# Reordering the start of the mLSTM stage, and taking the context's sum of squares on GpSimd

**Trace summary.** One profiled execution on the slowest core, in us unless ns is written; L12 is line 12 of the kernel. 1 busy time (PEld: TensorE's weight loads), 2 busy tenths in 40 slices (PEclk: granted clock), 3 DMA queues, 4 the chain that ended last, 5 costly groups with the idle time before them and its releaser, 6 DMA issues.

```text
span 3401.5 us, 49617 instructions
## 1 busy us (share of the span) xinstructions
PE 3332.3 (98%) x17286; PEld 2748.5 (81%) x17286; DVE 1626.1 (48%) x2523; ACT 1220.5 (36%) x1977; POOL 1797.0 (53%) x2004
## 2 busy tenths in 40 slices
PE   8999999999999999999999999999999999999998
PEld 6778888888768888888888778888888788778887
DVE  4533257788643238778746445211212754442113
ACT  4433343233434233333434553321212434533222
POOL 5325568887434558888365223433334464246555
PEclk9999999999999999999899999999999999999999
DMA  4212345454312335554243112212212442133323
GB/s 171 83 48 93 99 139 183 167 173 140 109 59 68 94 98 186 175 179 172 100 128 91 51 48 96 63 62 63 65 61 66 123 116 75 62 108 108 99 93 105
DMA packets 105271, 358.48 MB, mean 105 GB/s; under 512 B 11872, under 2 KB 20320, under 8 KB 103200
## 3 DMA queue, kind: packets, MB, share of 16 engines
q1 hardware_dynamic: 70560, 257.13, 23.4%
q10 hardware_dynamic: 34560, 99.30, 9.0%
HBM read 336.79 MB, written 8.59 MB: 102 GB/s over the span
## 4 chain that ended last, share of the span: by engine, by line
PE 66%; POOL 15%; issue 13%; DVE 3%; ACT 2%; DMA 1%; ACTq 0%; POOLq 0%; DVEq 0%; SPq 0%
POOL w_lo L576 15%; PE ps L1019 9%; PE ps L1020 9%; PE ps L1021 9%; PE ps L670 4%; PE ps L672 4%; PE ps L671 4%; PE ps L1127 3%; PE ps L1128 3%; PE ps L1129 3%; PE ps L925 2%; PE ps L927 2%; PE ps L926 2%; PE ps L1438 1%; PE ps L1278 1%
## 5 line engine op out<-in xcount | busy, mean ns | idle before, releaser
L576 POOL TENSOR_TENSOR w_lo<-w_raw,w_hi 128x256 fp32r<-128x256 f32 x1904 | 1690.7, 920 | 1554.6 <-ACT w_hi L1486 1541.3
L1486 ACT ACTIVATE w_hi<-w_raw 128x1024 fp32r<-128x1024 f32 x472 | 498.9, 1057 | 752.8 <-PE ps L1021 336.1
L670 PE MATMUL ps<-h_hi,w_hi 128*128 128x512 f32 x944 | 373.1, 395 | 0.0
L671 PE MATMUL ps<-h_lo,w_hi 128*128 128x512 f32 x944 | 368.5, 390 | 0.0
L672 PE MATMUL ps<-h_hi,w_lo 128*128 128x512 f32 x944 | 368.4, 390 | 0.0
L2329 DVE SCALAR_TENSOR_TENSOR ada_junk<-ada_w,c_silu 128x1024 f32<-128x1024 f32 x192 | 318.6, 1659 | 3.3
L1127 PE MATMUL ps<-c_hi,w_hi 128*128 128x512 f32 (+1 forms) x832 | 300.2, 361 | 6.5 <-DVE c_lo L2518 3.7
L1128 PE MATMUL ps<-c_lo,w_hi 128*128 128x512 f32 (+1 forms) x832 | 287.9, 346 | 0.0
L1129 PE MATMUL ps<-c_hi,w_lo 128*128 128x512 f32 (+1 forms) x832 | 287.5, 346 | 0.0
L1019 PE MATMUL ps<-c_hi,w_hi 128*128 128x512 f32 (+1 forms) x768 | 274.0, 357 | 2.5 <-DVE c_lo L2518 2.5
L1020 PE MATMUL ps<-c_lo,w_hi 128*128 128x512 f32 (+1 forms) x768 | 274.0, 357 | 0.0
(11 more groups left out here) (380 smaller groups left out, 6095.3 us busy)
## 6 DMA issues: line engine op xcount, KB each, us to landing
w_raw<-in_w SPq DMA_DIRECT2D x476, 512.0 KB, 3.5
ada_w<-in_ada ACTq DMA_DIRECT2D x96, 512.0 KB, 3.6
zs<-stage ACTq DMA_DIRECT2D x52, 128.0 KB, 2.1
m_row<-m_spill ACTq DMA_DIRECT2D x16, 384.0 KB, 5.4
wq_row<-wq_spill ACTq DMA_DIRECT2D x16, 384.0 KB, 5.6
x_spill<-x ACTq DMA_DIRECT2D x2, 2048.0 KB, 6.7
zs_m<-zm ACTq DMA_DIRECT2D x32, 128.0 KB, 2.6
bias<-in_rpb ACTq DMA_DIRECT2D x8, 512.0 KB, 4.1
```

The costliest lines, as they stand in the source:

```text
L576: last = nc.gpsimd.tensor_tensor(w_lo[:, j, c], w_raw[:, j % RAW, c], w_hi[:, j, c].bitcast(F), ALU.subtract)
L670: nc.tensor.matmul(bank, w_hi[:, j, w], rhs_hi[:, k, :], start=(k == 0), stop=False)
L671: nc.tensor.matmul(bank, w_hi[:, j, w], rhs_lo[:, k, :], start=False, stop=False)
L1486: nc.scalar.activation(w_hi[:, j, :], w_raw[:, j % RAW, :], ACT.Copy).then_inc(hi_ready, 1)
```

**Old kernel.**

| | value |
|---|---|
| time, median of 3 | 3403.29 us (3400.63 to 3403.89) |
| profiled execution | 3403.29 us, span 3401.5 us |
| TensorE busy | 3332.3 us (98%) |
| VectorE, ScalarE, GpSimd busy | 1626.1 (48%), 1220.5 (36%), 1797.0 us (53%) |
| TensorE's wait for `wv` before `mlstm_additions`, both layers | 3.1 us |
| TensorE's wait for the states before `mlstm_scores` | 4.2 us, then 2.0 us |
| mean granted clock, 1705 to 1715 us and 2720 to 2730 us | 0.89, 0.84 |

**Computes.**

```python
def rmsnorm_2(x, g):
    x32 = x.astype(jnp.float32)
    y = x32 * lax.rsqrt(jnp.mean(x32 * x32, axis=-1, keepdims=True) + EPS)
    return (y * g.astype(jnp.float32)).astype(x.dtype)
...
    def step(carry, xs):                     # mlstm_scan, both directions
        C, n, m = carry
        qc, kc, vc, ic, fc = xs
        b = jnp.cumsum(fc, axis=-1)
        d_intra = jnp.where(causal, b[..., :, None] - b[..., None, :] + ic[..., None, :], -jnp.inf)
        d_prev = b + m[..., None]
        m_t = jnp.maximum(d_prev, jnp.max(d_intra, axis=-1))
        w_intra = jnp.exp(d_intra - m_t[..., None])
        w_prev = jnp.exp(d_prev - m_t)
        s = jnp.einsum('bhtd,bhsd->bhts', qc, kc) * w_intra
        num = w_prev[..., None] * jnp.einsum('bhtd,bhde->bhte', qc, C) + jnp.einsum('bhts,bhse->bhte', s, vc)
        qn = w_prev * jnp.einsum('bhtd,bhd->bht', qc, n) + jnp.sum(s, axis=-1)
        h = num / jnp.maximum(jnp.abs(qn), jnp.exp(-m_t))[..., None]
        ...
        w_s = jnp.exp(d_end - m_new[..., None])
        C = w_c[..., None, None] * C + jnp.einsum('bhs,bhsd,bhse->bhde', w_s, kc, vc)
        ...
# second_block
    for l in range(DEPTH):
        h = rmsnorm_2(x, norm1_g[l]) * (1.0 + sc1) + sh1
        hc = rmsnorm_2(xc, norm1_g[l]) * (1.0 + sc1c) + sh1c
        y, yc = token_mixers(h @ w_in[l], hc @ w_in[l], ...)
        ...
```

**Patch.** The context's squares and their sum move from ScalarE and DVE to GpSimd: eight squares and seven additions of 128x256, put between the chunks' `lower` in the last sixteen chunks of the first model. On GpSimd `seen(0)` now comes before `values(0)`, and a wait for `qw_ready` is gone. TensorE transposes the gate columns before tile v1, not inside it. ScalarE reads the columns after the loads for the first slots are issued, and takes tile v1 (`take(5)`) after `weights(0)`. DVE forms the first weighted queries after tile v1, not before the states.

```diff
--- before.py
+++ after.py
@@ -326,8 +326,7 @@
     yn_lo = [sb(f"yn_lo{h}", at + 3 * KB, [ALL], R) for h, at in enumerate(YN)]
     u2_hi = sb("u2_hi", DYN, [KT, ALL], R)
     u2_lo = sb("u2_lo", DYN + 24 * KB, [KT, ALL], R)
-    sq_c = sb("sq_c", U + 24 * KB, [KT, CTX])
-    ctx_sum = sb("ctx_sum", U + 16 * KB, [CTX])
+    sq_c = sb("sq_c", U + 24 * KB, [2, CTX])
     diag_f = sb("diag_f", WV, [TT, P])
     x_spill = nc.dram_tensor("x_spill", [P, KT, SEQ], F, kind="Internal").ap()
     cx_spill = nc.dram_tensor("cx_spill", [P, KT, CTX], F, kind="Internal").ap()
@@ -389,7 +388,6 @@
 
         cx_loaded, c2_loaded, xf_done, spilled, reloaded = sem("cx_loaded"), sem("c2_loaded"), sem("xf_done"), sem("spilled"), sem("reloaded")
         mod_ready, gain_ready = sem("mod_ready"), sem("gain_ready")
-        sq_c_ready = sem("sq_c_ready")
         sq_c_added, sq_c_used, both_a, both_v, diag_c_ready, rb_c_ready = \
             sem("sq_c_added"), sem("sq_c_used"), sem("both_a"), sem("both_v"), sem("diag_c_ready"), sem("rb_c_ready")
         sq_2_added, sum_by_set, rb_f_ready = sem("sq_2_added"), sem("sum_by_set"), sem("rb_f_ready")
@@ -616,11 +614,10 @@
 
                 for p in range(RING, FILLS[0][0] + 2):
                     ahead(p)
+                seen(0)
                 values(0)
-                seen(0)
                 ahead(FILLS[0][0] + 2)
                 seen(1)
-                pool.wait_ge(qw_ready, L * SLOTS + 1)
                 for v in range(SLOTS):
                     hp, f = v // 2, v % 2
                     ahead(FILLS[v][0] + 3)
@@ -644,9 +641,31 @@
                 for p in range(TAIL + 5, TAIL + 7):
                     ahead(p)
 
-            with pool.Fori(0, START_2) as g:
+            def context_square(k):
+
+                one = sq_c[:, min(k, 1), :]
+                if k >= 2:
+                    pool.wait_ge(sq_c_added, 2 * k - 1)
+                nc.gpsimd.tensor_tensor(one, cx[:, k, :], cx[:, k, :], ALU.mult).then_inc(sq_c_added, 1)
+
+            def context_add(k):
+
+                pool.wait_ge(sq_c_added, 2 * k)
+                nc.gpsimd.tensor_tensor(sq_c[:, 0, :], sq_c[:, 0, :], sq_c[:, 1, :], ALU.add).then_inc(sq_c_added, 1)
+
+            BESIDE = 4
+            with pool.Fori(0, START_2 - BESIDE) as g:
                 for j in range(RING):
                     lower(g, j)
+            pool.wait_ge(cx_loaded, 16 * (DEPTH + 1))
+            for g in range(START_2 - BESIDE, START_2):
+                for j in range(RING):
+                    lower(g, j)
+                    n = (g - START_2 + BESIDE) * RING + j
+                    if n % 2 == 0:
+                        context_square(n // 2)
+                    elif n > 1:
+                        context_add(n // 2)
             at = START_2
             for L in range(DEPTH):
                 g0 = START_2 + L * G2
@@ -1001,9 +1020,9 @@
                 for k in range(KT):
                     pe.wait_ge(sq_ready, FIRST_MOD * KT + k + 1)
                     if k == KT - 1:
-                        pe.wait_ge(sq_c_added, DEPTH)
+                        pe.wait_ge(sq_c_added, 2 * KT - 1)
                         for t in range(CT):
-                            last = nc.tensor.matmul(ps[:, 7, t:t + 1], ctx_sum[:, t * P:(t + 1) * P], ones[:, 0:1],
+                            last = nc.tensor.matmul(ps[:, 7, t:t + 1], sq_c[:, 0, t * P:(t + 1) * P], ones[:, 0:1],
                                                     start=(t == 0), stop=True, skip_group_check=True)
                         last.then_inc(sq_c_used, 1)
                     for t in range(TT):
@@ -1163,8 +1182,8 @@
                             finish(p - 1)
                         if p == AT["k", 1] and q == 1:
                             mlstm_keys(L, 0, roped)
-                        if p == AT["v", 1] and q == 1:
-                            gate_columns_by_token(L)
+                    if p == AT["k", 1]:
+                        gate_columns_by_token(L)
                     if p == AT["v", 1]:
                         mlstm_additions(L, 0)
 
@@ -1705,11 +1724,6 @@
                     split(g0 + (last + k // RING), k % RING)
                     if k < 2:
                         ada_last(KT + k)
-                    if k < RING:
-                        if k == 0:
-                            act.wait_ge(cx_loaded, l * 16 + 32)
-                        two = slice(2 * k, 2 * k + 2)
-                        nc.scalar.activation(sq_c[:, two, :], cx[:, two, :], ACT.Square).then_inc(sq_c_ready, 1)
                     if k == 0:
                         act.wait_ge(layer_vec, l * 4 + 5)
                     act.wait_ge(x_added, l * N_MLP + (QUARTERS - 1) * KT + k + 1)
@@ -1918,17 +1932,15 @@
                 act.wait_ge(m_stored, (L + 1) * 32)
                 load_maxima(L, 0, first)
                 take(4)
-                gate_columns(L)
                 act.wait_ge(wq_stored, (L + 1) * 32)
                 load_query_weights(0)
-                take(FILLS[0][0] - 1)
                 load_maxima(L, 1, first)
+                gate_columns(L)
                 act.wait_ge(key_copied, L + 1)
                 weights(0)
                 for v in range(SLOTS):
                     hp, f = v // 2, v % 2
-                    if v:
-                        take(FILLS[v][0] - 1)
+                    take(FILLS[v][0] - 1)
                     if f == 0:
                         if hp + 1 < PAIRS:
                             if hp:
@@ -2389,9 +2401,6 @@
                     if k < RING:
                         r = (QUARTERS - 1) * 12 + KT + k
                         ada_products(l * 16 + r // 3, r % 3)
-                    if k == RING + 1:
-                        dve.wait_ge(sq_c_ready, l * RING + RING)
-                        nc.vector.tensor_reduce(ctx_sum[:, :], sq_c[:, :, :].rearrange("p k t -> p t k"), AX.X, ALU.add).then_inc(sq_c_added, 1)
                 lower(2 * l + 2, KT - 1, gain_mix)
 
 
@@ -2779,15 +2788,13 @@
                     dve.wait_ge(yhi_ready, L * 4 + (hp + 1))
                     nc.vector.tensor_tensor(ym_lo[:, hp, c], qm[:, hp, c], ym_hi[:, hp, c].bitcast(F), ALU.subtract).then_inc(ylo_ready, 1)
 
-                forward_queries(0)
                 states(0)
                 for v in range(SLOTS):
                     hp, f = v // 2, v % 2
                     turned_now = FILLS[v][0] - 1 in ROTATED
                     if not turned_now:
                         take(FILLS[v][0] - 1, L, g0, first)
-                    if v:
-                        forward_queries(v)
+                    forward_queries(v)
                     backward_queries(v)
                     weigh(v)
                     if turned_now:
```

**Estimate beforehand.** TensorE, busy 98% of the span, was taken to bound the kernel, so only its waits count. First layer 4.6, second 3 and clock 1 sum to about 8.5 us: 3411.8 us, range 3403.5 to 3420.

**Effect.** Slower: a run takes 0.55% more time than it did.

The kernel became slower: 3421.05 us against 3402.87 us (medians of six executions each), a ratio of 1.0055 with a 95% interval of 1.0044 to 1.0066, or about 15 to 22 us. The forecast was 3411.8 us, at most 3420. The profiled execution of after took 3420.34 us, its span 3418.3 us.

What follows compares the result with a forecast made beforehand.

Steps and rivals of the forecast that it cites:

- `wv` now hangs on the load of the maxima's rows: On GpSimd in the first mLSTM layer, mask additions wait for the maxima's rows; `wv` ready near 1712.7 us, not 1703.2.
- TensorE waits 3.6 us for the exponential: At the first mLSTM layer's start, gate transposes ahead of tile v1 make TensorE wait about 3.6 us for the decays' exponential.
- 4.6 us lost in the first layer and 3 in the second: Scores in the first mLSTM layer start near 1717.4 us instead of 1712.8; the second layer loses about 3 us.
- The fifteen small operations fit into GpSimd's idle time, so the context's part costs nothing: At the end of the first model, GpSimd's idle time takes the context's operations; TensorE gains and loses nothing.
- 1 us for the clock: Longer idle stretches at the mLSTM starts may lower the granted clock, already 0.89 and 0.84 there; 1 us added.
- The strongest way to not slower: Maxima's rows land before GpSimd could use them, later waits shrink, both layers cost nothing: 3403 us; same 0.29, faster 0.08.

**Why the prediction was right in direction and too small.**

**The main cause.** The change made the kernel 0.55% (about 18 us) slower in two separate ways: the mLSTM order cost 0.35% by itself, the context's sum on GpSimd 0.15% by itself. The edit that costs most by itself is the swap on GpSimd: with the mask additions put ahead of `wv`, and nothing else changed, the kernel took 3414.7 us against 3402.7, ratio 1.0035, because `wv` then stands behind a DMA load. TensorE waited 10.8 us for it in the first layer and 6.6 us in the second (3.1 us in the two together before), while 6.2 us of waits for the states went. The edits of the order do not add up: with the whole order but `wv` first again the kernel still took 3410.5 us against 3413.6, as ScalarE's later copy of tile v1 then held TensorE up for 3.5 us.

**"`wv` now hangs on the load of the maxima's rows": right.** GpSimd started the masks at 1711.93 us, released by that load, and ended `wv` at 1719.6; by the trace before, where the masks started 9.9 us after the exponential (1704.93 against 1694.98), the same distance was to be expected, and it came: 9.9 us. TensorE's wait for `wv` was 5.3 us and not about 7, because tile v1 ended 1.7 us later than forecast (1707.4 and not 1705.7, counted on the clock of the trace before); 1.3 of these 1.7 us are its 12 transposes, which ran at half clock.

**"TensorE waits 3.6 us for the exponential": right**, 3.51 us measured. But these 3.6 us were not the price: with the early transposes kept, and `wv` on GpSimd and ScalarE's copy of tile v1 back in their old places, the first layer came out 2.0 us ahead of before. The new wait of 3.5 us there stood against waits of 1.4 us for `wv` and 4.2 us for the states, which were gone. The forecast had this right in its arithmetic by counting both waits against one chain and not as a sum.

**"4.6 us lost in the first layer and 3 in the second": right mechanism, too small.** The forecast counted to the start of the scores (its own figures for the second layer, 5.5 less 2.0, give 3.5 rather than 3). Counted from the exponential, the scores started 6.8 us later in the first layer (24.55 us behind it against 17.80) and 5.9 us in the second (21.43 against 15.53). Some came back behind them: to DVE's first work on the results the loss was 5.2 us (35.20 against 30.00) and 4.3 us (30.82 against 26.48).

**"The fifteen small operations fit into GpSimd's idle time, so the context's part costs nothing": this step failed.** The share of busy time used was an average: 219 us of 300 between 1400 and 1700 us, which leaves 81 us. In the last layer's feed-forward stage of the first model the four operations that compute a chunk's `w_lo` take 5.6 us and a chunk has 5.44, so there is no idle time: 0.3 us in 30. Fifteen operations of 0.6 to 1.7 us put GpSimd further behind. It then freed the raw weight buffers late, the weights landed late, ScalarE stood at its split ahead of `u_hi`, and TensorE waited 3.6 us near 1591 us. With this part alone the same wait (3.5 us) was there and the kernel took 3407.2 us against 3402.9; in its trace the context's sum came 5.9 us later than before. With 14 of the 15 operations on a quarter of the tokens, which cut their time from 16.8 to 12.2 us, the wait was 1.6 us.

**"1 us for the clock": the term that was mis-sized most.** Of 16.8 us of span, 8.0 are more busy time for the same 17286 matmuls. These 8.0 us are a second way of cutting the same 16.8: 2.9 of them lie before the context's sum and others in the two mLSTM starts. The windows show it around the new wait near 1591 us (us, busy time of PE, PEld, DVE, ACT, POOL, granted clock, DMA share, GB/s):

```profile
1580.00:1590.00 10.00, 10.00 (x45) 8.07 (x43) 9.78 (x13) 2.66 (x4) 10.00 (x8) 1.00 0.52 156
1590.00:1595.00 5.00, 1.27 (x5) 0.62 (x4) 1.23 (x3) 1.58 (x2) 4.92 (x7) 0.88 0.44 147
1595.00:1600.00 5.00, 5.00 (x12) 3.94 (x13) 4.78 (x7) 1.06 (x1) 5.00 (x5) 0.50 0.50 190
1600.00:1605.00 5.00, 5.00 (x22) 4.04 (x22) 4.82 (x7) 2.24 (x3) 5.00 (x5) 0.94 0.48 181
```

After a wait of 3.6 us TensorE ran at 0.50, which is 1.2 GHz where 1.00 is 2.4 GHz, and issued 12 matmuls in 5 us, against 22 in the next 5 us. The Trainium skill ("TensorE: Matmul & The Clock Gate", What's actually happening) says that a monitor of TensorE's activity gates its clock between these two levels and lowers it after idleness; this trace agrees. In the first mLSTM layer the 24 matmuls behind the wait for `wv` took 2.87 us instead of 1.55, and the 12 transposes before them 2.8 us instead of 1.5. With the context's part alone TensorE's busy time grew by only 0.7 us; the stretch at half clock behind its new wait was there, but a later one at the norm, where TensorE ran at half clock before too, was shorter.

**The strongest way to not slower**, that the rows of maxima land before GpSimd could use them, did not occur: GpSimd was idle for 15 us until they had landed.

**What stays open.** With `wv` first, tile v1 taken in time and only the early transposes and the later copies left, TensorE's waits did not grow (68.8 us idle against 69.2), yet the timed median was 3409.2 us, ratio 1.0023. Its trace was longer than before by 3.6 us, outside the two mLSTM starts: from 1840 to 1880 us the mean granted clock was 0.91, against 1.00 before (which had 0.91 from 1920 to 1940 us, where this one had 1.00), and from 2820 to 2850 us it was 0.89 against 0.94. The trace of the whole change shows the same in the 2.7 us that it lost between the two mLSTM starts: 0.91 from 1850 to 1890 us. So does the swap alone, with 0.91 from 1840 to 1880 us, where the context's part alone had 1.00. The place is not fixed: with the order and `wv` first it was 1.00 there too, and that trace still lost 2.7 us between the two starts. In all five traces with a changed mLSTM start the stretch between the two starts lost 2.2 to 4.4 us, in the two traces with only the context's part 0.3 and 1.0. Why an edit in the start moves or lengthens a stretch at half clock over 100 us later, where the waits are the same, no run tells.

**What to carry to other kernels.**

An engine's idle time has to be read from the stretch into which work is moved, against the time that a step takes there: sixteen operations in 22.4 us against a step of 5.44 us for every four leave nothing, though the engine's share over 300 us was 73%. Work moved to an engine that frees buffers is paid for by whoever waits for the next load, even two engines further on. Where an engine makes two things that a later engine needs, putting the one that waits for a DMA ahead of the one that doesn't makes both as late as the DMA. A new wait on a busy TensorE has to be priced at more than its length: behind the one of 3.6 us near 1591 us it ran at half clock for 6.8 us, while behind the one of 1.6 us, with the smaller operations, there was no such stretch.

**What the runs showed of the hardware.**

- GpSimd's 128x256 subtraction took from 728 to 1729 ns, median 1185, in one stretch of the kernel before:

```profile
L576 POOL TENSOR_TENSOR w_lo<-w_raw,w_hi x169: 728/1185/1729, 1400.8 to 1629.3; 128x256 fp32r<-128x256 f32 x169
```

  The mean was 1441 ns while DVE was busy 29.5 of 30 us. The Trainium skill ("GPSIMD Engine Reference", Specifications) says that GpSimd shares its SBUF interfaces with VectorE and contends with instructions of DVE that have two SBUF inputs. The trace fits that; no run took DVE's work away.
- An operation on a quarter of the columns wasn't a quarter as long there: the additions went from a median of 1184 ns (256 columns) to 1297 ns (64 columns) in that stretch, while the fastest went from 725 to 319 ns. Cutting the size of a small GpSimd operation beside a busy DVE saved little.
- Stretches at half clock vary between executions in code that is the same: the one near 832 us lasted 3.4 us in the trace before and in that with the swap alone, 6.8 us with the whole change and with the order alone, and 10.2 us with the order and `wv` first. Effects of 1 to 3 us in a single trace are within this.
